# Prompt attention of a two-layer streaming encoder: moving the finishing passes of a top-k search to later query tiles

## The diff under test

The prompt's twelve finishing parts started at u = 1 (tile 0), one every second half-block; they now start at u = 64 (tile 4). The samples' counting steps were three half-blocks apart (u = 0 to 29) and are now eight apart (u = 0 to 79). The samples' seven finishing parts started at u = 56 (middle of tile 3) and now start at u = 97 (tile 6). The wait ahead of the sample loads moves from the first block of tile 6 to that of tile 7.

```diff
--- before.py
+++ after.py
@@ -2220,7 +2220,7 @@
     def value_parts(t, part):
         return [c for c in range(t + 1) if max(0, c - 1) == part]
 
-    SIGN_STEP, first_sample = 3, env["sample_steps"]
+    SIGN_STEP, first_sample = 8, env["sample_steps"]
     settled = SIGN_STEP * (BITS - first_sample)
 
     with ExitStack() as ctx:
@@ -2238,7 +2238,7 @@
             sem("ap_" + n) for n in ("inv_set", "inv_turned", "inv_rows_set", "inv_done", "inv_out", "o_set"))
         first = env["sample_first"] = SampleFirst(nc, env)
         mask_set, mask_out = sem("ap_mask_set"), sem("ap_mask_out")
-        searched = 2 * blocks.index((SEARCHED[-1][0], 0))
+        searched = 2 * blocks.index((SEARCHED[-1][1], 0))
         block = ctx.enter_context(nc.Block())
 
         @block.sync
@@ -2418,8 +2418,9 @@
                     search_p.finish_part(dve, score, mask_p[:, mask_at(t):mask_at(t + 1)], ties_p[:, 0:score.shape[1]], m, part - 2)
 
             PROMPT_PARTS = [(m, part) for m in range(2) for part in range(2 + Search.PARTS)]
-            finish_at = settled + 2 * len(PROMPT_PARTS) + 2
-            assert finish_at + 2 * FINISH_PARTS <= 2 * blocks.index((SEARCHED[-1][0], 0))
+            prompt_at, finish_at = 2 * blocks.index((SEARCHED[1][0], 0)), 2 * blocks.index((SEARCHED[-1][0], 0)) + 1
+            assert prompt_at + 2 * len(PROMPT_PARTS) <= 2 * blocks.index((SEARCHED[-1][0], 0))
+            assert settled < finish_at and finish_at + 2 * FINISH_PARTS <= searched + 2
             for p in range(2):
                 dve.wait_ge(k_hi_set, p + 1)
                 dve.tensor_tensor(k_lo[:, p, 0:T_PROMPT], k_sb[:, p, 0:T_PROMPT], k_hi[:, p].bitcast(F32), ALU.subtract).then_inc(k_lo_set, 1)
@@ -2475,7 +2476,7 @@
                     step, at = divmod(u, SIGN_STEP)
                     if at == SIGN_STEP - 1 and step < BITS - first_sample:
                         decide_samples(dve, env, first_sample + step)
-                    part, at = divmod(u - 1, 2)
+                    part, at = divmod(u - prompt_at, 2)
                     if at == 0 and 0 <= part < len(PROMPT_PARTS):
                         finish_prompt(*PROMPT_PARTS[part])
                     part, at = divmod(u - finish_at, 2)
```

## What the kernel has to compute

```python
score = jnp.einsum('bth,bths->bts', wb.astype(F32), jax.nn.relu(dots))
score = jnp.where(admissible[None], score, -jnp.inf)
sel_val, sel_idx = lax.top_k(score, n_sel)
...
logits = jnp.einsum('btkgd,btskd->btkgs', qg, kg, preferred_element_type=F32) * scale
logits = jnp.where(valid[:, :, None, None, :], logits, -jnp.inf)
p = jax.nn.softmax(logits, axis=-1).astype(vg.dtype)
o = jnp.einsum('btkgs,btskd->btkgd', p, vg)
```

## Baseline

| | us |
|---|---|
| median of 3 runs | 3546.32 (3540.3 to 3546.87) |
| profiled execution, its time | 3547.75 |
| profiled execution, its span | 3546.0 |
| TensorE matmul busy | 3309.1 (93%) |
| VectorE busy | 2119.3 (60%) |
| ScalarE busy | 1175.2 (33%) |
| start of the first maxima of the prompt attention | 2094.91 |

### Profiler output for the unedited kernel

One profiled execution on the slowest core, in us unless ns is written; L12 is line 12 of the kernel. 1 busy time (PEld: TensorE's weight loads), 2 busy tenths in 40 slices (PEclk: granted clock), 3 DMA queues, 4 the chain that ended last, 5 costly groups with the idle time before them and its releaser, 6 DMA issues. The chain is left out here.

```text
span 3546.0 us, 49609 instructions
## 1 busy us (share of the span) xinstructions
PE 3309.1 (93%) x19332; PEld 3017.4 (85%) x19332; DVE 2119.3 (60%) x3933; ACT 1175.2 (33%) x1970; POOL 244.7 (7%) x368
## 2 busy tenths in 40 slices
PE   5999999979999999999788968998999999999998
PEld 4999999969999999998645953556798999999997
DVE  5677777755555555556788676653435555555556
ACT  4443333341111111114238767774423111111113
POOL 3000000010000000002100011000020000000002
PEclk8999999979999999999659978999999999999999
DMA  2111111101111111112012210107611111111111
GB/s 96 43 44 49 43 43 49 43 22 53 37 42 41 43 47 44 36 45 91 16 36 78 89 52 19 46 11 230 236 48 39 36 48 37 53 36 42 42 42 68
DMA packets 58588, 196.41 MB, mean 55 GB/s; under 512 B 7224, under 2 KB 23616, under 8 KB 53760
## 3 DMA queue, kind: packets, MB, share of 16 engines
q1 hardware_dynamic: 54224, 172.64, 15.3%
q0 software_dynamic: 4144, 20.71, 1.5%
HBM read 170.84 MB, written 22.49 MB: 55 GB/s over the span
## 5 line engine op out<-in xcount | busy, mean ns | idle before, releaser
L321 PE MATMUL ff1lin<-ff1h_hi,ff1w_hi 128*128 128x384 f32 x1056 | 354.8, 336 | 7.0 <-DVE ff1w_lo L315 5.7
L321 PE MATMUL ff0lin<-ff0h_hi,ff0w_hi 128*128 128x384 f32 x1056 | 353.8, 335 | 4.4 <-DVE ff0w_lo L315 4.4
L323 PE MATMUL ff1lin<-ff1h_hi,ff1w_lo 128*128 128x384 f32 x1056 | 353.9, 335 | 0.0
L322 PE MATMUL ff1lin<-ff1h_lo,ff1w_hi 128*128 128x384 f32 x1056 | 353.9, 335 | 0.0
L322 PE MATMUL ff0lin<-ff0h_lo,ff0w_hi 128*128 128x384 f32 x1056 | 353.3, 335 | 0.0
L323 PE MATMUL ff0lin<-ff0h_hi,ff0w_lo 128*128 128x384 f32 x1056 | 353.2, 334 | 0.0
L321 PE MATMUL hg_lin<-hg_h_hi,hg_w_hi 128*128 128x384 f32 x768 | 266.3, 347 | 15.7 <-POOL hg_h_lo L165 14.3
L322 PE MATMUL hg_lin<-hg_h_lo,hg_w_hi 128*128 128x384 f32 x768 | 259.0, 337 | 0.0
L323 PE MATMUL hg_lin<-hg_h_hi,hg_w_lo 128*128 128x384 f32 x768 | 258.9, 337 | 0.0
L321 PEld LDWEIGHTS ff1lin<-ff1h_hi,ff1w_hi 128*128 128x128 f32 x1056 | 199.2, 189 | 9.0 <-DVE ff1w_lo L315 6.3
L1206 DVE TENSOR_TENSOR x<-x,ff1lin 128x384 f32<-128x384 f32 x264 | 141.8, 553 | 103.1 <-PE ff1lin L323 101.7
(11 more groups left out here) (431 smaller groups left out, 7495.8 us busy)
## 6 DMA issues: line engine op xcount, KB each, us to landing
ff_raw<-in_weights SPq DMA_DIRECT2D x132, 512.0 KB, 3.6
hg_raw<-in_weights SPq DMA_DIRECT2D x40, 512.0 KB, 3.6
as_keys<-in_cache_k SPq DMA_DIRECT2D x16, 1024.0 KB, 6.1
as_vals<-in_cache_v SPq DMA_DIRECT2D x8, 2048.0 KB, 12.6
se_keys<-in_cache_ki SPq DMA_DIRECT2D x8, 1024.0 KB, 4.9
pb_raw<-in_weights SPq DMA_DIRECT2D x12, 512.0 KB, 3.6
x<-in_x SPq DMA_DIRECT2D x3, 1536.0 KB, 7.1
x_keep<-x POOLq DMA_DIRECT2D x1, 4608.0 KB, 17.7
```

Of the source, the lines that this page charges most:

```text
L321: pe.matmul(out, w_hi, x_hi, start=start, stop=False)
L322: pe.matmul(out, w_hi, x_lo, start=False, stop=False)
L323: return pe.matmul(out, w_lo, x_hi, start=False, stop=stop)
```

## Expected

The prediction took VectorE to bound the prompt attention in two stretches and TensorE elsewhere; 10 + 8 + 12 - 1.5 - 6 = 22.5 us less gave 3523 us, range 3513 to 3536.

## Measured

The kernel needs nearly the same time, 0.24% more.

The changed kernel takes 3554.47 us (median of 20 runs, 3547.87 to 3560.3); the kernel before, timed beside it, takes 3546.82 (3539.76 to 3549.71). The ratio is 1.0024, interval 1.0017 to 1.0030: slower by about 8 us, where 22 us less were forecast.

A forecast was written before the change was run, and what follows sets the result against it.

The forecast's parts named there:

- the counting passes that leave them: Tiles 0 and 1: three counting passes of 2.0 us on ScalarE gone from tile 0, and three from tile 1.
- 10 us less in tile 0, 8 in tile 1: Tile 0 falls to 18 to 19 us, held by TensorE; tile 1 loses 8 us if TensorE's clock rises sooner.
- 12 us less in the second half of tile 3: With the samples' finishing gone, the second half of tile 3 (25.5 us) should look like its first (13.2): 12 less.
- 1.5 us lost in tiles 4 and 5: The prompt's short passes nearly fit VectorE's free time in tiles 4 and 5, costing 1.5 us.
- 6 us on tile 6: The samples' passes outlast a block's idle time, so TensorE stalls behind the maxima in tile 6: 6 us lost.
- strongest counter-case: Clock at half through tiles 0 and 1 (8 us won), tile 3 gives 8, tiles 4 to 6 cost 18: 3548 us.

## Looking back

### Why the prediction was wrong

The main cause of the slowdown is the samples' counting steps. Ten Sign passes of 2.0 us on ScalarE had run in tiles 0 and 1 beside a busy VectorE. Six of them now fall into tiles 2 to 4, ahead of exponentials that TensorE waits for: from the end of tile 1 to the sixth block of tile 3 these waits are 10.0 us, and 3.9 with the counting put back. With the counting alone put back to every third half-block from tile 0 the kernel took 3543.95 us instead of 3554.47, no longer slower than before; with the passes left in place but cut to 128 columns it took 3536.71. So of the 31 us between the forecast of 3523 us and the measured 3554.47, the length of these passes is 17.8. The other 13.7 are about what two terms were short by, 7.7 us in tiles 4 and 5 and 5.3 in tile 6 (points 4 and 5; an estimate, from single profiles).

1. The step that failed: the prediction credited tiles 0 and 1 with the counting passes that leave them and put no price on the ones that arrive; it took VectorE to be the only engine that changes in tiles 2 to 4. From the end of tile 1 to the sixth block of tile 3 the changed kernel runs four Sign passes. That part takes 62.9 us. It takes 50.2 with the counting put back, which leaves one pass there, still in tile 1, and 50.2 with the four passes cut to 128 columns. So a pass of 2.0 us costs 3.2 us (12.7 over four) to 4.2 (over the three that are more). Against the kernel with the counting put back, 7.3 of the 12.7 us are longer matmul time for the same work (52.3 against 45.0 us of TensorE busy), which is the lower clock (0.82 against 0.96 granted), and 5.4 are idle time. This is no fixed price: with all ten passes begun at tile 2 and packed every third half-block, eight more in the same part cost 15.1 us, 1.9 each.

2. "10 us less in tile 0, 8 in tile 1": VectorE was a limit there, as said, but so was ScalarE. Tile 0 and the first six blocks of tile 1 give 12.4 us (50.8 to 38.4), and nothing behind them. With the Sign passes cut to 128 columns they give 17.8: the 18 us needed the counting passes that stay to cost nothing. With the prompt's passes moved and the counting left early, ScalarE was busy for 14.58 of the first 14.96 us, VectorE for 5.92:

```profile
2093.22:2108.18 14.96, 8.18 (x44) 5.59 (x44) 5.92 (x42) 14.58 (x37) 3.66 (x9) 0.50 0.25 70
```

In the changed kernel TensorE's clock stayed at 0.50 for the first 26 us and was 0.63 over the next 13: in the order of the blocks it rose no sooner than before (0.50, then 0.62), though the prompt's passes were gone.

3. "12 us less in the second half of tile 3": right in kind and size. With only the samples' passes moved, the blocks from the third of tile 3 to the sixth of tile 4 went from 59.4 to 45.1 us, 14.3 less. In the changed kernel Sign passes and the prompt's passes took it back, and the same blocks give only 0.6.

4. "1.5 us lost in tiles 4 and 5": mis-sized. With the counting left early in both kernels, moving the prompt's passes takes the blocks from the end of tile 3 to the sixth of tile 5 from 68.6 us to 77.8, 9.2 us, and wins 7.5 in tile 0 and the first six blocks of tile 1; the whole move comes out near zero (3542.04 us without it, 3543.95 with it). VectorE's mean idle share said that these passes, the larger ones of 0.6 to 2.4 us, nearly fit. They did not: with the prompt's passes moved, TensorE waited for the maxima in these blocks (total us, times, longest), and without it no such wait shows:

```profile
PE ap_bank L2285 <- DVE ap_part_max L2437: 4.4, 4, 1.5
```

5. "6 us on tile 6": mis-sized. From the end of tile 5 to the sixth block of tile 6 it was 11.3, and much the same with every kernel that has the samples' passes there (11.3 to 11.9). The prediction counted the stall and not the clock. The longest pass and the stall behind it, in the kernel after (timeline; TensorE's idle time and releaser at the end of its line):

```profile
2321.30 4.45 DVE L1882 TENSOR_TENSOR_SCAN score_s<-ap_ties 128x2064 f32<-128x2064 bf16 x1
...
2327.38 0.79 PE L2285 MATMUL ap_bank<-ap_k_hi,ap_q_hi 64*128 64x512 f32 x2 [3.19 <-DVE ap_part_max L2437]
```

A pass of 4.45 us leaves TensorE waiting 3.19 us for the maxima. Over the four blocks around it (28.47 us, 21.01 before) TensorE's busy time rises from 20.73 to 25.03 us for the same work, with the clock at 0.83: the larger half of the 7.5 us lost is clock.

6. The prediction named as its strongest counter-case, at 3548 us, a clock that stays at half in tiles 0 and 1 and passes that stall the full engine in tiles 4 to 6, for 18 us. Both are seen: the clock for the first 26 us, and 17.1 us lost from the end of tile 4 to the sixth block of tile 6 (5.8 and 11.3). It, too, left out ScalarE.

What was right: the samples' finishing passes are worth moving. That move alone gave 3542.04 us, ratio 0.9987 (0.9978 to 0.9996), for it won 14.3 us around the end of tile 3 and cost 11.3 in tile 6, less 1.1 behind it. The sample loads, moved with them, did have tile 7 to land.

### What to carry to other kernels

When work is moved, price it on every engine and in every stage where it arrives, in the order in which that engine will run it: a pass on an engine that is three quarters busy can still stand in front of the one instruction that the limiting engine waits for. On TensorE a stall costs its own length and then the lower clock behind it, here about as much again. Move one thing at a time: of the three moves here one won 5 us, one made 2 to 4 us either way and one lost 10 to 16.

### What the runs showed of the hardware

TensorE's clock gave way to short stalls. From the end of tile 1 to the sixth block of tile 3 of the changed kernel TensorE waited 13 times for exponentials, 10.0 us in 63, never over 1.7 us at once, and the granted clock was 0.74 to 0.86 in four successive groups of four blocks. With the counting put back to tiles 0 and 1 (11 waits, 3.9 us in 50, none over 0.5) it was 0.83 in the first of them and 1.00 in the other three. Around a single wait of 1.52 us the clock was 1.00 in the 3.6 us ahead of the pass and 0.50 in the 3.5 us behind it.

So a Sign pass of 2.0 us cost 3.2 to 4.2 us there where it stood alone, and 1.9 where eight more were packed into the same blocks. In tile 0 and the first six blocks of tile 1 five more of them cost 4.9 us (38.4 us with four of them, 43.3 with nine), 1.0 us each. That this is because TensorE is mostly at half clock there anyway, with little clock to lose, is argued and was not tried. Some clock was lost there too: the third group of four blocks had 0.62 with the counting put back and 0.82 with no Sign pass in it.
